# Pairwise adds of squares on VectorE, and half as many column sums on TensorE, in cross-attention

**Profiler page.** How to read it: one execution, slowest core, us unless ns; L and a number is a source line. 1 busy time by engine, 2 the same in 40 slices (tenths; PEclk the granted TensorE clock), 3 DMA queues, 4 the chain that set the end, 5 groups by cost and what they waited for, 6 DMA issues and landing times.

```text
span 3316.3 us, 49706 instructions; the slowest of 8 cores (3293.8 to 3316.3 us)
## 1 busy us (share of the span) xinstructions
PE 3101.1 (94%) x16916; PEld 1517.9 (46%) x17206; DVE 1390.3 (42%) x2458; ACT 1185.1 (36%) x2324; POOL 401.1 (12%) x391
## 2 busy tenths in 40 slices
PE   4999999799999999999998687999999999999998
PEld 1555555344444444444443344444444444444443
DVE  3444345466322435354213787566422223222222
ACT  2656555455212211211223555545322223212311
POOL 4111011000100000000002341100001011110100
PEclk9999999899999999999999798999999999999999
DMA  9577668486721121223116576786611011101100
GB/s 195 126 174 155 152 163 226 112 192 174 156 67 35 43 77 61 66 84 100 42 45 178 129 159 153 140 210 172 168 42 51 3 49 52 51 1 51 51 26 26
DMA packets 198532, 344.61 MB, mean 104 GB/s; under 512 B 100752, under 2 KB 131728, under 8 KB 192400
## 3 DMA queue, kind: packets, MB, share of 16 engines
q1 hardware_dynamic: 168112, 248.55, 24.6%
q0 software_dynamic: 30176, 92.86, 16.1%
HBM read 269.52 MB, written 115.89 MB: 116 GB/s over the span
## 4 chain that ended last, share of the span: by engine, by line
PE 81%; DMA 8%; DVE 3%; ACT 2%; issue 2%; SPq 2%; POOL 0%; DVEq 0%; ACTq 0%; POOLq 0%
PE ps L689 75%; DMA wvT<-ca_wv 3%; PE ps L826 2%; DMA xB<-scr_res 2%; SPq L354 2%; DMA xA<-x 1%; ACT sq L1063 1%; PE ps L658 1%; PE ps L882 1%; DMA xA<-scr_res 1%; DVE xn L1383 1%; SPq L348 1%; DMA wkT<-ca_wk 1%; PE ps L743 1%; DMA l_wi<-l_w_in 0%
## 5 line engine op out<-in xcount | busy, mean ns | idle before, releaser
L689 PE MATMUL ps<-xn,wgu 128*128 128x512 bf16 x5518 | 1222.2, 380 | 9.5 <-DVE xn L1383 2.6
L689 PEld LDWEIGHTS ps<-xn,wgu 128*128 128x128 bf16 x5632 | 551.4, 98 | 671.0 <-issue 11.5
L1289 ACT ACTIVATE scr<-ps 128x512 f32<-128x512 f32 x352 | 210.1, 597 | 1348.5 <-PE ps L689 1264.1
L689 PE MATMUL ps<-hid,wdn 128*128 128x512 bf16 x2760 | 609.2, 380 | 12.1 <-DVE u L1859 9.3
L1774 DVE TENSOR_TENSOR hid<-scr,ps 128x512 bf16<-128x512 f32 x352 | 241.5, 687 | 849.2 <-PE ps L689 565.8
L689 PEld LDWEIGHTS ps<-hid,wdn 128*128 128x128 bf16 x2816 | 275.9, 98 | 342.9 <-issue 12.3
L689 PE MATMUL ps<-xn,l_wi 128*128 128x512 bf16 x996 | 232.4, 387 | 15.7 <-DVE xn L1383 6.5
L1397 DVE TENSOR_TENSOR xB<-xB,ps 128x512 f32<-128x512 f32 x152 | 103.0, 686 | 320.7 <-PE ps L689 310.5
L689 PE MATMUL ps<-cpt,cvw 128*128 128x512 bf16 x1006 | 228.2, 384 | 7.3 <-ACT cpt L1263 6.4
L689 PE MATMUL ps<-cm,xn 128*128 128x512 bf16 x993 | 219.9, 379 | 1.6
L681 POOL TENSOR_TENSOR rstd<-sq 128x512 f32<-128x512 bf16 x23 | 26.5, 1154 | 1462.1 <-ACT sq L1063 1462.1
(11 more groups left out here) (268 smaller groups left out, 2757.2 us busy)
## 6 DMA issues: line engine op xcount, KB each, us to landing
xA<-scr_res SPq DMA_DIRECT2D x100, 512.0 KB, 6.9
scr_res<-xB SPq DMA_DIRECT2D x60, 512.0 KB, 3.2
xB<-scr_res SPq DMA_DIRECT2D x60, 512.0 KB, 7.7
scr_res<-xA SPq DMA_DIRECT2D x48, 512.0 KB, 3.5
wgu<-ffn_gu POOLq DMA_DIRECT2D x22, 1024.0 KB, 12.8
xA<-x SPq DMA_DIRECT2D x32, 512.0 KB, 13.9
xB<-xp SPq DMA_DIRECT2D x32, 512.0 KB, 9.4
scr_res<-xC POOLq DMA_DIRECT2D x32, 512.0 KB, 10.5
```

Source lines behind the costliest of these rows:

```text
L689: i = pe.matmul(pb, lhs(k), rhs(k), start=k == 0, stop=k == n - 1)
L1289: a.activation(self.scr[:, hc % 2, :], self.bank_of(("ga", li, u, hc)), AF.Silu).then_inc(A.up(("ev", "ga", li, u, hc)))
```

**Timings so far.**

- device time, median of 3: 3319.93 us
- profiled execution: 3317.84 us, span of its slowest core 3316.3 us
- spans of the 8 cores: 3293.8 to 3316.3 us
- TensorE matmuls (PE): busy 3101.1 us, 94%
- VectorE (DVE): busy 1390.3 us, 42%
- ScalarE (ACT): busy 1185.1 us, 36%
- column sums (L658) on the slowest core: 206 matmuls recorded, busy 67.3 us
- squares from `xA` (L1063): 256 blocks, busy 144.2 us, 622 ns each

**Reference program.**

```python
def rmsnorm(x, g):
    xf = x.astype(jnp.float32)
    y = xf * lax.rsqrt(jnp.mean(xf * xf, axis=-1, keepdims=True) + EPS)
    return (y * g.astype(jnp.float32)).astype(x.dtype)

def cross_attention(xn, memn, wq, wk, wv, wo):
    ...
    sc = jnp.einsum('bshd,bmhd->bhsm', q, k).astype(jnp.float32) * (CA_HEAD_DIM ** -0.5)
    p = jax.nn.softmax(sc, axis=-1).astype(v.dtype)
    o = jnp.einsum('bhsm,bmhd->bshd', p, v).reshape(bn, s, D_MODEL)
    return o @ wo

for i in range(DEPTH):
    ...
    x = x + mix
    x = x + cross_attention(rmsnorm(x, ca_norm[i]), rmsnorm(mem, ca_mem_norm[i]),
                            ca_wq[i], ca_wk[i], ca_wv[i], ca_wo[i])
    x = x + swiglu(rmsnorm(x, ffn_norm[i]), ffn_w_gate[i], ffn_w_up[i], ffn_w_down[i])
```

**Change tried.** In twelve steps of attention (the squares of tiles 2 to 7 and of the first feed-forward tile in the first layer, of tiles 3 to 7 in the second), VectorE adds each odd block of squares to the even one before it, in place and in bf16, and TensorE sums the four results. The adds of blocks 0 to 3 stand ahead of VectorE's last softmax weights, those of blocks 4 to 7 behind them. The sums stand after the first and the third block of the output projection, where four stood before the first and four after the second. ScalarE waits for the add, where it waited for TensorE, before it overwrites an even block.

```diff
+PAIRS = [("C0", i) for i in range(2, NT)] + [("F0", 0)] + [("C1", i) for i in range(3, NT)]
...
+    def pe_pairs(self, pe, key, dcs):
+
+        V, P = self.V, self.P
+        if dcs[0] == 1:
+            self.open(pe, ("rms",) + key, "a")
+        for dc in dcs:
+            pe.wait_ge(V.s, V[("pair",) + key + (dc,)])
+            pe.matmul(self.bank_of(("rms",) + key), self.ones_bf[:], self.sq[:, dc % 4, :], start=dc == 1, stop=dc == 7).then_inc(P.up(("sqr",) + key + (dc,)))
+
+    def dve_pairs(self, v, key, dcs):
+
+        V, A = self.V, self.A
+        for dc in dcs:
+            v.wait_ge(A.s, A[("sq",) + key + (dc,)])
+            v.tensor_tensor(self.sq[:, dc % 4, :], self.sq[:, dc % 4 - 1, :], self.sq[:, dc % 4, :], ALU.add).then_inc(V.up(("pair",) + key + (dc,)))
...
         late = u + 1 == NT
-        if nxt is not None and not late:
-            self.pe_sums(pe, nxt, range(0, 4))
         if u == 0:
             pe.wait_ge(self.cvw_in.s, self.cvw_in[li])
         pe.wait_ge(A.s, A["ev", "t", li, u, 3])
         for dc in range(8):
-            if nxt is not None and not late and dc == 2:
-                self.pe_sums(pe, nxt, range(4, 8))
+            if nxt is not None and not late and dc in (1, 3):
+                self.pe_pairs(pe, nxt, (1, 3) if dc == 1 else (5, 7))
             self.group(pe, ("cvo", li, u, dc), "v", lambda hm: cvw[:, hm, dc * 128:(dc + 1) * 128], lambda hm: cpt[:, hm, :], 8)
...
     def wait_square(self, a, key, dc):
 
+        if key in PAIRS and dc % 2 == 0:
+            a.wait_ge(self.V.s, self.V[("pair",) + key + (dc + 1,)])
+            return
...
-    def dve_softmax(self, v, li, u):
+    def dve_softmax(self, v, li, u, nxt=None):
         for b in range(4):
             self.dve_max(v, li, u, b, (0,))
             if b > 0:
                 self.dve_weights(v, li, u, b - 1)
             self.dve_max(v, li, u, b, (1,))
+        if nxt is not None:
+            self.dve_pairs(v, nxt, (1, 3))
         self.dve_weights(v, li, u, 3)
+        if nxt is not None:
+            self.dve_pairs(v, nxt, (5, 7))
 
     def dve_cross(self, v, li, u):
         if u + 1 < NT and (li, u) != (1, 0):
-            self.dve_softmax(v, li, u + 1)
+            self.dve_softmax(v, li, u + 1, self.cross_next(li, u))
```

**Predicted.** TensorE was taken to bound the kernel. Per step 2.3 - 0.86 - 0.2, about 1.2 us, over twelve steps made 14 us (7 with slow adds), set at 13: 3307 us, range 3300 to 3315.

**Effect.** The kernel needs nearly the same time, 0.32% less.

The changed kernel takes 3311.31 us in the median of 12 runs where the kernel before takes 3324.24 us in its 12; leaving out the runs in which one die ran at a lower clock, the ratio is 0.9968 (95% interval 0.9957 to 0.9979). That is 0.32%, or about 10.6 us. The profiled execution took 3304.13 us in place of 3317.84 us.

A forecast was written before the change was run, and what follows sets the result against it.

The forecast's parts named there:

- price for one step: In each attention step, 2.3 us of sums less 0.86 us for four matmuls and a 0.2 us wait: about 1.2 us gained.
- nothing would absorb the gain: After the twelve changed steps: the last weight loads follow the last steps, so the 14 us counted should reach the total.
- a side effect that it named: In VectorE's queue: second adds hold up the residual sums after them; 1.5 us more a step, 3338 us; chance of slower 0.03.
- TensorE bounds the steps: In the profiled stretch TensorE is busy 38.64 of 39 us at clock 1.00, so shortening its queue should shorten the kernel.
- the first four sums: Column sums before the output projection: 1.50 us before the change, where four matmuls by themselves need about 0.86 us.
- the wait for the adds: After the projection's first block, ending near 736.7, TensorE waits 0.2 us for adds done near 736.9; about 0.9 if slow.
- The place of the sums matters: First sums run behind ScalarE's squares, about 0.55 us apart; the projection's first block, put ahead, covers that wait.
- VectorE's adds fit into its idle time: Between VectorE's last maximum and the reciprocal, 1.66 us idle holds two adds, estimated 0.35 us each, even at 0.68 us.
- The risk that it named: Second adds delay VectorE's residual sums and so the next scores' normalised blocks: 1.5 us more a step, 3338 us; slower 0.03.

**Why the prediction was right, and where it was not.**

The prediction was 3307 us, 13 us faster, range 3300 to 3315; measured was 3311.31 us and a ratio of 0.9968 (0.9957 to 0.9979), about 10.6 us faster. Its direction and its price for one step held. One step of its argument failed, that nothing would absorb the gain, and a side effect that it named came in part. The main cause of the measured gain is the new place of the sums: by the steps of attention in the traces it alone brings 10.9 of the change's 12.8 us.

- **TensorE bounds the steps, so a shorter list shortens them: right.** An undisturbed step of attention went from 31.62 to 30.38 us, 1.24 us, where 1.2 us was forecast. Two terms were each a little large and cancelled: the first four sums had cost 1.35 us in most steps, not 1.50 us, and the wait for the adds was 0.1 us, not 0.2 us. The seven steps of the first layer took 9.9 us less in the mean of the cores.
- **The place of the sums matters, because before they ran behind the squares: right.** With all eight sums kept and only moved behind the first and third block of the output projection, the kernel took 3309.6 us, ratio 0.9963 (0.9947 to 0.9979), within the noise the same as the change; a step took 31.14 us, as two groups of sums cost 0.86 us each where the first had cost 1.35 to 1.50 us. With the adds and only four sums, but in the old place, the kernel took 3321.35 us, ratio 1.0 (0.9986 to 1.0013): TensorE waited 1.58 us for VectorE's adds and a step grew to 32.12 us. So the adds with half the sums cost 0.50 us a step in the old place and gain 0.76 us (31.14 to 30.38) in the new one. Of the 9.1 us that this should add over twelve steps, only about 2 us arrived; most of the rest was lost in the second layer, for the reason given two points below.
- **VectorE's adds fit into its idle time at about 0.35 us each, and TensorE waits 0.2 us for them: right.** Two adds took 0.74 us, a single one 0.42 us, and the first two sums cost 0.55 us where two need 0.43 us, a wait of 0.12 us. The Trainium skill (VectorE: DVE Perf Modes, the perf-mode tier table) puts an add of two bf16 tiles at twice the rate of an fp32 one. With the fixed cost of about 150 cycles that the same page measures (the section on the TRN2 errata), an estimate for 512 columns is 0.42 us; the trace agrees, with 419 ns in the median of 48 adds.
- **Nothing absorbs the gain, since the last weight loads follow the last steps: wrong.** Not the last loads mattered but those in the middle of the second layer. Three one-megabyte weight loads are released when a tile has landed, ahead of another tile's store, and the next tile's load follows that store into the same place. The store now starts 7.7 to 8.1 us ahead of the next step's transposes, where it started 10.2 us ahead: the step is 1.24 us shorter, and VectorE's second pair of adds, 0.75 us, stands ahead of the residual sums that the store waits for. How much of the collision each brings stays open, but neither brings much by itself. With all eight sums only moved, a step of 31.14 us and the same weight loads, the store started 9.9 us ahead and the fourth step took 31.18 us in the mean; with the adds and the sums in the old place, a step of 32.12 us, it started 9.8 us ahead and the fourth step took 32.12 us on seven cores and 37.16 us on one. On core 7 of the changed kernel the store took 16.6 us in place of 10.9 us, the next squares waited 5.15 us for their tile, TensorE waited 3.98 and 1.94 us for the adds, and its next 16 matmuls ran at a mean clock of 0.57 in 5.82 us in place of 3.61 us. The second layer's five steps gained 2.9 us, not the 6 us counted for them. With nine weight loads held back in both kernels they gained 7.1 us (159.1 to 152.0 us), all steps at 30.4 to 30.5 us, though the changed kernel then took 3350.13 us (the kernel before 3366.78 us), since the next stage's first tile came late. With the group of three cut to two, the changed kernel took 3301.73 us, ratio 0.9937 (0.9923 to 0.9951), and the kernel before took 3317.5 us, ratio 0.9986 (0.9976 to 0.9997). By the steps, the collision took about 4 us of the change.
- **The risk that it named, that the second adds delay the residual sums, and so the normalised blocks that the next scores need: the first half came, the second did not.** In steady steps the residual sums begin 9.5 us ahead of the next transposes, where they began 11.7 to 11.9 us ahead. The scores still follow the transposes without a wait, and TensorE is busy for 39.00 of 39 us where it had been busy for 38.64 us. The delay was paid by another route, the later store of the step above.

That the total came near the forecast is in part luck: the first layer gave 9.9 us where 8.4 us was counted, half of the surplus in its first step, which waits for a tile (42.65 to 40.62 us), and the second gave 2.9 us where 6 us was counted. What stays open: why both kernels gained more from spread weight loads than their steps show (about 4.6 us with 1.9 us in the five steps before the change, some 10 us with 4.2 us after it), and what the moved sums without the adds would give with spread loads, which was not run.

**What to carry to other kernels.**

Where TensorE waits for a short chain on other engines, first put independent matmuls of its own between the chain's start and the point of use; half the sums at a point where TensorE waits anyway gained nothing here (3321.35 us), while all eight, moved behind a block of useful work, gained 0.37%. When a step gets shorter, look at the transfers that do not: check for each load how long before its use it lands, and what traffic is released ahead of it. Look also at what an added instruction stands in front of: here the adds delayed the residual sums, these the store, and the store the next tile's load, for which TensorE then waited up to 4 us. Holding traffic back wholesale only moves the collision (the changed kernel went to 3350.13 us); moving one load to a tile later removed most of it (a fourth step of 30.66 us in place of 34.56 us).

**What the runs showed of the hardware that was not expected.**

Two waits of TensorE cost more than their length: behind idle times of 3.98 and 1.94 us, 5.9 us together, the mean granted clock was 0.57 and 16 matmuls took 2.2 us longer. A tile's store slowed from 10.9 to 16.6 us with the same three weight loads in flight, issued 3.4 us ahead of it in place of 6.0 us, and its length set the next load's start. The two lie on different queues; the Trainium skill (DMA: Bandwidth & Descriptors, Queues, rings and completion order) says that each DMA engine takes turns between the queues that have work for it, and the trace agrees in so far as neither was served first to its end: the weight loads took 17.7 us in place of 13.1 us at the same time.
